# The MLP's down product of a hybrid layer as seven Strassen products of quadrants, on one Trainium2 core

### Which function is being tuned?

```python
def sq_relu_mlp(h, w_up, w_down):
    return jnp.square(jax.nn.relu(h @ w_up)) @ w_down      # (512,1024)@(1024,4096), (512,4096)@(4096,1024)
...
        y = sq_relu_mlp(h, w_mlp_up[l], w_mlp_down[l])
        x = x + gt_f * rms_norm(y, g_post_mlp[l])
```

### What does the change do?

With A the weights in quadrants (rows of the hidden width, halves of 512 output columns) and B the activations in quadrants (halves of the hidden width, halves of the tokens), the product is made by seven products of quadrants. Each of the seven has 16 hidden blocks, taken in 4 groups of 4, and 2 token blocks of 128; a group has 24 matmuls with 512 moving columns. Three products use one weight quadrant as loaded; the four others use sums, which VectorE makes in float32 before the split. Three of these four (S1, S2, S4) are kept in `wsum` and changed in place by one more load each; S3 is made from two loads per chunk inside the ring `raw` of four slots. VectorE also makes sums of activations in place. The first and second copies of partial results go to SBUF. `GROUP` activations are split in a ring of two slots, in the place of four slots of one block.

```diff
+    KHALF = FB // 2
+    GROUP = 4
+    DGROUPS = KHALF // GROUP
+    CHUNKS = 2 * DGROUPS
...
+        wsum = at("wsum", [P, CHUNKS, D], O_YB)
...
+        D_A11, D_A12, D_S1, D_S2, D_S3, D_A22, D_S4 = range(PRODUCTS)
...
+        DOWN_LOADS = ([(D_A11, c, 0, 0, False) for c in range(CHUNKS)] + [(D_A12, c, 1, 0, False) for c in range(CHUNKS)]
+                      + [(D_S1, c, 1, 1, True) for c in range(CHUNKS)] + [(D_S2, c, 0, 0, True) for c in range(CHUNKS)]
+                      + [(D_S3, c, 0, r, r == 1) for c in range(CHUNKS) for r in range(2)]
+                      + [(D_A22, c, 1, 1, False) for c in range(CHUNKS)] + [(D_S4, c, 1, 0, True) for c in range(CHUNKS)])
+        ADDED = [(p, c) for p, c, _, _, added in DOWN_LOADS if added]
...
+        HSUM_ORDER = (D_S1, D_S3, D_S2, D_A22)
...
+            def load_part(n):
+                p, c, upper, right, _ = DOWN_LOADS[n]
+                if n >= RING:
+                    q, d, _, _, added = DOWN_LOADS[n - RING]
+                    if added:
+                        sp_eng.wait_ge(wadd_ready, ADDED.index((q, d)) + 1)
+                    else:
+                        sp_eng.wait_ge(w_lo_ready, split_count(U_DOWN + CHUNKS * q + d))
+                sp_eng.dma_start(raw[:, n % RING, :].rearrange("p (k n) -> p k n", k=2),
+                                 w_dn_part(upper, right, c)).then_inc(raw_in[n % RING], 16)
...
+            def hidden_hi(a):
...
+                    act.wait_ge(unit_done, U_DOWN + 2 * a - 2)
...
+                A(hd_hi[:, a % 2, :, :], hid_part(upper, late, g), ACT.Copy).then_inc(hd_hi_ready, 1)
...
+            def split_lo_down(i):
+                dve.wait_ge(w_hi_ready, split_count(U_DOWN + i))
+                V.tensor_tensor(w_lo[:, i % RING, :], chunk_f32(i), f(w_hi[:, i % RING, :]), ALU.subtract).then_inc(w_lo_ready, 1)
+
+            def add_part(i):
+                p, c = divmod(i, CHUNKS)
+                if (p, c) in ADDED:
+                    n = load_place(p, c, True)
+                    dve.wait_ge(raw_in[n % RING], landed_count(n))
+                    if p == D_S1:
+                        dve.wait_ge(rows_in[c], rows_before(c) + 16)
+                    elif p == D_S3:
+                        dve.wait_ge(raw_in[(n - 1) % RING], landed_count(n - 1))
+                    V.tensor_tensor(chunk_f32(i), chunk_f32(i), raw[:, n % RING, :], ALU.add).then_inc(wadd_ready, 1)
...
+            for a in range(2, DGROUPS * PRODUCTS):
+                p, g = divmod(a, DGROUPS)
+                hidden_lo(a)
+                split_lo_down(2 * a)
+                add_part(2 * a + 2)
...
+                split_lo_down(2 * a + 1)
+                add_part(2 * a + 3)
...
+                if p <= D_S2:
+                    hidden_sum(p, g)
...
+            for t in range(2):
+                dve.wait_ge(d_summed, summed_count(D_A12, t))
+                z_gain(t, 0, d_p1[:, t, :])
+                dve.wait_ge(y_sq, 3 * TB + 3 * t + 3)
+                z_gain(t, 1, ps[:, DR1 + t, :])
+                z_rows(t, 2 * t + 2)
+            for t in range(2, TB):
+                dve.wait_ge(d_summed, summed_count(D_S3, t - 2))
+                dve.wait_ge(z_out, 2 * (t - 2) + 2)
+                z_gain(t, 1, d_p5[:, t - 2, :])
+            for t in range(2, TB):
+                down_add(d_u2, D_S4, t - 2)
+                dve.wait_ge(d_summed, summed_count(D_S4, t - 2))
+                z_gain(t, 0, d_u2[:, t - 2, :])
+                z_rows(t, t + 5)
...
+            def down(a, tb, ks):
+
+                p, g = divmod(a, DGROUPS)
+                for k in ks:
+                    i = 2 * a + k // 2
+                    if k % 2 == 0:
+                        pe.wait_ge(w_lo_ready, split_count(U_DOWN + i))
+                    cs = slice(k % 2 * HALF, (k % 2 + 1) * HALF)
+                    mm = mm3(ps[:, D_BANK[p] + tb, :], hd_hi[:, a % 2, k, tb * P:(tb + 1) * P],
...
```

More of the change, by code:

```diff
@@ L192, in hybrid_layer_kernel @@
         cf = at("cf", [P, 2, SEQ], O_GS)
-        hd_hi = at("hd_hi", [P, RING, SEQ], O_HM, f32r)
-        hd_lo = at("hd_lo", [P, RING, SEQ], O_HM + 8 * KIB, f32r)
-        y2 = at("y2", [P, D], O_MR)
+        hd_hi = at("hd_hi", [P, 2, GROUP, TOK], O_HM, f32r)
+        hd_lo = at("hd_lo", [P, 2, GROUP, TOK], O_HM + 8 * KIB, f32r)
+        wsum = at("wsum", [P, CHUNKS, D], O_YB)
+        d_p1 = at("d_p1", [P, 2, HALF], O_MB)
+        d_u2 = at("d_u2", [P, 2, HALF], O_MB + 4 * KIB)
+        d_p5 = at("d_p5", [P, 2, HALF], O_MB + 8 * KIB)
+        y2 = at("y2", [P, 2, D], O_MR)
         junk2 = at("junk2", [P, D], O_GS)
@@ L223, in hybrid_layer_kernel @@
         xr_in3 = sem("xr_in3")
[L224 to L237, removed]
+        rows_in0 = sem("rows_in0")
+        rows_in1 = sem("rows_in1")
+        rows_in2 = sem("rows_in2")
+        rows_in3 = sem("rows_in3")
+        rows_in4 = sem("rows_in4")
+        rows_in5 = sem("rows_in5")
+        rows_in6 = sem("rows_in6")
+        rows_in7 = sem("rows_in7")
+        rows_in8 = sem("rows_in8")
+        rows_in9 = sem("rows_in9")
+        rows_in10 = sem("rows_in10")
+        rows_in11 = sem("rows_in11")
+        rows_in12 = sem("rows_in12")
+        rows_in13 = sem("rows_in13")
         raw0_in0 = sem("raw0_in0")
@@ L254, in hybrid_layer_kernel @@
         bmod_in = sem("bmod_in")
+        wadd_ready = sem("wadd_ready")
         gbc_in = sem("gbc_in")
@@ L447, in hybrid_layer_kernel, with load_place, landed_count, rows_before @@
         TX2, TX1, TX3, TX4 = range(4)
+        D_A11, D_A12, D_S1, D_S2, D_S3, D_A22, D_S4 = range(PRODUCTS)
+        DR1, DR3, DR2 = 2, 4, 6
+        D_BANK = (DR1, DR3, DR2, DR1, DR1, DR1, DR2)
+        WSUM_SLOT = (2, 6, 0, 4, 1, 5, 3, 7)
+        DOWN_LOADS = ([(D_A11, c, 0, 0, False) for c in range(CHUNKS)] + [(D_A12, c, 1, 0, False) for c in range(CHUNKS)]
[3 more added lines that the diff above has]
+        ADDED = [(p, c) for p, c, _, _, added in DOWN_LOADS if added]
+        def load_place(p, c, added):
+            return [(q, d, more) for q, d, _, _, more in DOWN_LOADS].index((p, c, added))
+        def landed_count(n):
+            return raw_count(U_DOWN) + 16 * (n // RING)
+        def rows_before(b):
+            return 16 * len(range(b, NB * len(GROUPS), M0_BUFS))
+        def chunk_f32(i):
+            p, c = divmod(i, CHUNKS)
+            return wsum[:, WSUM_SLOT[c], :] if p in (D_S1, D_S2, D_S4) else raw[:, load_place(p, c, False) % RING, :]
+        def w_dn_part(upper, right, c):
+            k = KHALF * upper + 2 * c
+            return w_dn_v[:, k:k + 2, right * HALF:(right + 1) * HALF]
+        def hid_part(upper, late, g):
+            k = KHALF * upper + GROUP * g
+            return hid[:, k:k + GROUP, late * TOK:(late + 1) * TOK]
+        HD_PART = {D_A11: (0, 0), D_A12: (1, 0), D_S1: (0, 0), D_S2: (0, 0), D_S3: (0, 1), D_A22: (0, 0), D_S4: (1, 1)}
+        HSUM_ORDER = (D_S1, D_S3, D_S2, D_A22)
+        def wait_down(eng, p, tb):
+            if tb == 0:
+                eng.wait_ge(prod_done, PRODUCTS * NPAIR + p + 1)
+            else:
+                eng.wait_ge(unit_done, U_DOWN + CHUNKS * (p + 1))
+        def hsum_count(p, g):
+            return 4 + DGROUPS * HSUM_ORDER.index(p) + g + 1
+        def copied_count(p, tb):
+            return 2 * (D_A11, D_S1, D_S2).index(p) + tb + 1
+        def summed_count(p, tb):
+            return 2 * (D_S3, D_A12, D_S4).index(p) + tb + 1
+        SUMMED_WITH = {D_S3: D_S1, D_A12: D_A11, D_S4: D_S2}
         def over_pairs(eng, step):
@@ L588, in _ @@
                 sp_eng.sem_inc(loads_begun, 1)
[L589 to L592, removed]
+                load_part(j)
+            load_wsum(0)
+            load_wsum(1)
+            sp_eng.wait_ge(prod_done, PRODUCTS * (NPAIR - 1) + AFTER_P1)
+            load_wsum(2)
+            load_wsum(3)
+            sp_eng.wait_ge(prod_done, PRODUCTS * (NPAIR - 1) + AFTER_P2)
+            load_wsum(4)
+            load_wsum(5)
+            load_part(RING)
+            sp_eng.wait_ge(prod_done, PRODUCTS * (NPAIR - 1) + AFTER_P3)
+            load_wsum(6)
+            load_wsum(7)
+            for n in range(RING + 1, len(DOWN_LOADS)):
+                load_part(n)
             for t in range(TB):
@@ L937, in hidden_f1, with down_hi, down_copy @@
                 A(hid[:, ds(NCONV + 2 * n, 1), :], cf[:, 0:1, :], ACT.Square).then_inc(hid_ready, 1)
[L939 to L949, removed]
+            def hidden_hi(a):
+                p, g = divmod(a, DGROUPS)
+                if a == 0:
+                    act.wait_ge(prod_done, PRODUCTS * (NPAIR - 1) + AFTER_P6)
+                elif a == 1:
+                    act.wait_ge(prod_done, PRODUCTS * (NPAIR - 1) + AFTER_P5)
+                else:
+                    act.wait_ge(unit_done, U_DOWN + 2 * a - 2)
+                upper, late = HD_PART[p]
+                if p in HSUM_ORDER:
+                    act.wait_ge(tx_f32, hsum_count(p, g))
+                else:
```

(186 more changed lines are left out.)

54 lines of the change are left out of this document (20 added, 34 removed).

### What did one profiled run look like?

The page is one execution under the profiler, slowest core; times in us unless marked ns, Lnnn a source line. Parts: engine busy times, 40 slices in busy tenths (PEclk is TensorE's granted clock), DMA queues, the critical chain, the costliest instruction groups (busy, mean ns, idle before and its releaser), DMA issues.

```text
span 824.2 us, 12511 instructions
## 1 busy us (share of the span) xinstructions
PE 815.0 (99%) x4292; PEld 704.3 (85%) x4292; DVE 507.1 (62%) x672; ACT 440.4 (53%) x655; POOL 29.1 (4%) x30
## 2 busy tenths in 40 slices
PE   8999999999999999999999999999999999999997
PEld 8887888888888888888888899999999888888885
DVE  4776666665585655665784688777776533333335
ACT  6557777776664443444243657666676632233332
POOL 1640000000000000000000000000000000000000
PEclk8999999999999999999999999999999999999999
DMA  9951433326096666676437031333333423322302
GB/s 320 348 159 33 118 109 108 107 78 182 26 271 190 201 188 178 193 204 178 128 127 231 1 103 52 103 102 102 103 109 119 155 103 102 99 82 99 102 1 102
DMA packets 132895, 109.52 MB, mean 133 GB/s; under 512 B 4460, under 2 KB 117252, under 8 KB 132868
## 3 DMA queue, kind: packets, MB, share of 16 engines
q1 hardware_dynamic: 132772, 109.12, 44.3%
q10 hardware_dynamic: 64, 0.02, 0.0%
q0 software_dynamic: 32, 0.02, 0.0%
HBM read 107.04 MB, written 2.10 MB: 132 GB/s over the span
## 4 chain that ended last, share of the span: by engine, by line
PE 94%; DVE 2%; ACT 1%; DMA 1%; issue 1%; SPq 0%; ACTq 0%; DVEq 0%
PE ps L438 31%; PE ps L439 30%; PE ps L440 30%; PE ps L1488 1%; DMA graw<-in_w_gate_i_dram 1%; PE ps L1509 0%; DMA erows<-in_b_mod_dram 0%; PE ps L1653 0%; PE ps L1496 0%; DVE sp L1075 0%; PE ps L1522 0%; DVE w_lo L1143 0%; PE ps L1625 0%; PE ps L1626 0%; PE ps L1535 0%
## 5 line engine op out<-in xcount | busy, mean ns | idle before, releaser
L438 PE MATMUL ps<-ht_hi,w_hi 128*128 128x512 f32 x448 | 175.5, 392 | 0.0
L439 PE MATMUL ps<-ht_lo,w_hi 128*128 128x512 f32 x448 | 174.7, 390 | 0.0
L440 PE MATMUL ps<-ht_hi,w_lo 128*128 128x512 f32 x448 | 174.4, 389 | 0.0
L1051 DVE TENSOR_TENSOR w_lo<-raw,w_hi 128x1024 fp32r<-128x1024 f32 x100 | 121.9, 1223 | 57.0 <-ACT w_hi L653 55.1
L653 ACT ACTIVATE w_hi<-raw 128x1024 fp32r<-128x1024 f32 x96 | 100.4, 1050 | 32.6 <-PE ps L440 30.9
L438 PEld LDWEIGHTS ps<-ht_hi,w_hi 128*128 128x128 f32 x448 | 84.3, 188 | 18.7 <-issue 1.0
L438 PE MATMUL ps<-w_hi,hd_hi 128*128 128x512 f32 x256 | 99.6, 389 | 0.0
L439 PE MATMUL ps<-w_lo,hd_hi 128*128 128x512 f32 x256 | 99.6, 389 | 0.0
L440 PE MATMUL ps<-w_hi,hd_lo 128*128 128x512 f32 x256 | 99.6, 389 | 0.0
L440 PEld LDWEIGHTS ps<-ht_hi,w_lo 128*128 128x128 f32 x448 | 84.3, 188 | 17.8
L439 PEld LDWEIGHTS ps<-ht_lo,w_hi 128*128 128x128 f32 x448 | 84.3, 188 | 17.1
(11 more groups left out here) (234 smaller groups left out, 1504.0 us busy)
## 6 DMA issues: line engine op xcount, KB each, us to landing
raw<-in_w_in_dram SPq DMA_DIRECT2D x48, 512.0 KB, 4.8
modraw<-in_w_mod_dram SPq DMA_DIRECT2D x32, 512.0 KB, 4.0
raw<-in_w_mlp_down_dram SPq DMA_DIRECT2D x32, 512.0 KB, 3.3
up_raw<-in_w_mlp_up_dram SPq DMA_DIRECT2D x56, 256.0 KB, 3.5
mod_raw<-in_w_mod_dram SPq DMA_DIRECT2D x32, 256.0 KB, 7.3
xs<-in_x_dram SPq DMA_DIRECT2D x8, 512.0 KB, 5.7
raw<-in_w_a_out_dram SPq DMA_DIRECT2D x8, 512.0 KB, 5.3
raw<-in_w_b_out_dram SPq DMA_DIRECT2D x8, 512.0 KB, 5.6
```

Of the source, the lines that this page charges most:

```text
L438: nc.tensor.matmul(dst, l_hi, r_hi, start=first, stop=False, skip_group_check=chained)
L439: nc.tensor.matmul(dst, l_hi, r_lo, start=False, stop=False, skip_group_check=chained)
L440: return nc.tensor.matmul(dst, l_lo, r_hi, start=False, stop=last, skip_group_check=chained)
L1051: V.tensor_tensor(w_lo[:, slot, :], raw[:, slot, :], f(w_hi[:, slot, :]), ALU.subtract).then_inc(w_lo_ready, 1)
```

### How fast was the old version?

| what | value |
|---|---|
| times of three runs | 825.58, 826.06, 826.78 us |
| span of the profiled execution | 824.2 us |
| TensorE matmuls busy | 815.0 us (99%) |
| VectorE busy | 507.1 us (62%) |
| ScalarE busy | 440.4 us (53%) |
| chain that ended last, share of TensorE | 94% |
| highest DMA rate in one of 40 slices of the span | 348 GB/s |
| end of the last matmul to end of the span | 818.6 to 824.2 us |

### What did the forecast say?

The prediction took TensorE to bound the down product before the change, with VectorE and S3's load waits adding time after it: 826.1 - 21.7 + 11.5 + 2 + 31 + 6 = 855 us, range 842 to 868.

### Did it help?

Run time went up by 4.1%.

The changed kernel took 859.74 us (median of 4 runs, 858.83 to 860.67), the kernel before 826.42 us (median of 4 runs beside them, 825.58 to 827.05): a ratio of 1.0406, 95% interval 1.0391 to 1.042, so 33.3 us slower. The profiled execution spans 858.7 us against 824.2 us, 34.5 us more.

The account below looks back on a forecast made before the run.

Parts of the forecast that it names:

- the main cause: In S3, base loads start only after the split two chunks before, with VectorE and soon TensorE idle: +31 us.
- 5.2 us for a pair of loads: In S3, the time taken for two loads together to land, twice in each of three steps.
- The lower bound: In S3, the least time for two loads together: 3.7 us, from 1 MB at 348 GB/s plus an issue.
- The saving of 21.7 us: In the down product, TensorE alone would save 96 matmuls of 0.226 us each: 21.7 us.
- VectorE's steps of six operations: Last of A12, all of S1 and S2: nine steps of 6.8 us, 1.4 us over TensorE's group, +11.5 us.
- Steps of five operations: In the VectorE loop, steps of five operations take 5.7 us each, about +2 us in all.
- The end: Behind the last matmul, VectorE's owed norms and sums take about 11.5 us instead of 5.6, +6 us.
- the sum began the product at full pace: The forecast's sum of terms, 855 us, had no term for the hand-over from up to down product.
- A fall of the clock: In S3, a lower granted clock after the idle stretches could add some us; not in the sum.

### Why was the prediction right?

The direction, the range (842 to 868 us) and the main cause held; the time was 4.7 us above the 855 us given. The terms are compared by the spans of the profiled executions, which differ by 34.5 us where the terms add up to 28.8. The seven products are named as in the diff and run in its order: A11, A12, S1, S2, S3, A22, S4. Each has four groups of 24 matmuls, 5.44 us a group where TensorE does not wait.

**The main cause of the outcome is when S3's loads may start.** Each chunk of S3, the one weight sum made from two fresh loads, holds two of four buffer slots. Its first load may start only when VectorE has split the chunk two before it, the second is queued behind the first, and VectorE's next instruction is the sum that waits for both. The trace shows six such waits of 5.25 to 5.50 us, 32.0 us together, with TensorE idle behind them: three groups of 24 matmuls took 16.4 to 16.7 us in the place of 5.44. With two more slots and all the work kept, the kernel took 836.06 us in the place of 859.74; with the second load left out, 826.57 us. I had said 5.2 us for a pair of loads (from 3.3 us for one, between bounds of 3.7 and 6.6) and +31 us in all; it was 5.3 us, 32.0 us of waits, and those three groups cost 33.2 us. That 5.2 came so near is in part luck: it was picked between the bounds, which leave 22 to 40 us for six waits. The lower bound was also added up wrongly: 1 MB at 348 GB/s is 3.0 us, which with one issue of 0.33 us gives 3.3 us, and 3.7 only with two. Not counted was the fourth, 7.28 us, 1.8 us too long: A22's first chunk is loaded into a slot that S3 frees late, so its split waited 3.23 us, and TensorE waited 1.56 us for a sum of partial results that VectorE makes behind this split. With one load per S3 chunk that group took 5.44 us.

**The saving of 21.7 us is real.** It is 96 matmuls fewer at 0.2266 us; A12 ran at exactly that pace, and A22 and S4 but for 0.1 us.

**VectorE's steps of six operations.** Said: where VectorE has six operations in a step, it takes 6.8 us against the 5.4 us of TensorE's group; nine such steps, +11.5 us. Measured: 6.81 us in seven of the eight groups of S1 and S2 and 6.54 us in one, +10.7 us. The ninth step, S2's last, delays the first group of S3, which took 6.40 us where S3 had no waits for loads, +1.0 us; so +11.7 us in all. With the sums of these two products made over 16 of 1024 columns all eight took 5.44 us and the kernel 10.1 us less. The pace of 1.14 us per operation was read from starts; with the duration of 1.22 us the step would have come out as 7.3 us and the term at about 17 us.

**Steps of five operations: said +2 us in all, measured about 0.5 us** (two groups of 5.67 and 5.68 us in S3 with its waits for loads out of the way), and nothing in S4. A step of 5.67 us against 5.44 us is 0.23 us too long, and four of them, 0.9 us, fit into the lead that VectorE had from A22, where it stood idle for 1.80 and 0.75 us in two steps.

**The end: said +6 us for the norms and sums that VectorE still owes behind the last matmul, measured +5.1 us.** VectorE reached the first of the last two token blocks at 849.50 us, 1.3 us after the last matmul, and needed 3.3 us for each.

**What failed: the sum began the product at full pace.** It held no term for the hand-over from the up product to the down product, and the third group of A11, the first product, took 9.80 us: +4.7 us in A11, the largest of the errors; the others, taken by stage, nearly cancel: S1 and S2 cost 10.7 us where 11.5 was said (-0.8), S3 and all behind it up to the last matmul 35.2 where 33 was said (+2.2), the end 5.1 for 6 (-0.9), and the first matmul started 0.5 us later. Of the eight loads that bring `wsum`, six were put ahead of the fifth load of the ring of four slots and two more ahead of the sixth; the DMA engines ran at 356 to 410 GB/s for 15 us, and the ring's loads, which had taken 3.3 us to land, took 7.5 in the median and 11.4 at most. With the eight spread out the kernel took 856.58 us and A11 21.94 us. The order of the loads was there to be read before: twelve loads of 512 KB, the ring's sixth the last of them, are 6.3 MB, by estimate 18 us at the 348 GB/s of the busiest slice before. Issued from 636.7 us on they would have landed at about 654.8 us, while TensorE wants the chunk of the sixth load, split, at about 657.9 us. That gives a stage with hardly any margin, though not the size of the loss: the sixth load landed at 658.0 us and TensorE went on at 660.39.

**A fall of the clock "could add some us": in S3 it did not, in A11 it did.** TensorE's timeline in A11 of the changed kernel:

```profile
660.39 0.50 PE L444 MATMUL ps<-w_hi,hd_hi 128*128 128x512 f32 x1 [2.37 <-DVE w_lo L1557]
...
661.46 0.63 PE L445 MATMUL ps<-w_lo,hd_hi 128*128 128x512 f32 x1
661.88 0.63 PE L446 MATMUL ps<-w_hi,hd_lo 128*128 128x512 f32 x1
...
664.84 0.39 PE L444 MATMUL ps<-w_hi,hd_hi 128*128 128x512 f32 x1
665.07 0.40 PE L445 MATMUL ps<-w_lo,hd_hi 128*128 128x512 f32 x1
```

After 2.37 us of idle time the matmuls from 661.46 to 664.84 us start about 0.42 us apart, then 0.23 again: eight intervals at the lower level of 1.2 GHz, 3.38 us in the place of 1.81, so 1.6 us of A11's loss. TensorE waited for nothing from there to the end of A11. In S3 the mean granted clock was 0.76 of full speed, so part of the stretch ran at 1.2 and part at 2.4 GHz, yet VectorE waited six times for loads there and never for TensorE, so the slower matmuls only filled time in which TensorE would have been idle.

### What carries over to other kernels?

A ring of slots hides a load only if the slot was freed a whole load time before the data are needed. Count it in the order of the consumer's instructions: a slot freed by the instruction just before the one that waits hides nothing, and a product that needs two slots per chunk halves the ring. Two more slots, which let the loads start a chunk earlier, gave 23.7 us back here. When TensorE loses an eighth of its matmuls, add up the other engines' operations per group against the shorter group, by starts and not by durations, and stage by stage: here VectorE had 19% more busy time in the whole kernel (601.0 us after 507.1), but in two stages six operations in a step, where a group of TensorE has time for 4.8. Prefetches that nobody needs soon go behind the loads that the next group waits for; that gave 3.2 us here, of 4.5 won at first, since some later loads came late in turn.

### What did the runs show of the hardware?

Loads of the down weights ran at 356 to 410 GB/s for 15 us on this core, with this kernel on one core alone. The 348 GB/s of the kernel before is the mean of a slice of 20.6 us; in slices of 0.5 us that kernel reaches 401 GB/s too. The Trainium skill, DMA: Bandwidth & Descriptors, Specifications, gives about 358 GB/s as the limit of HBM per core, and further down, under Bandwidth, calls it what each core gets when both cores that share the memory stream. The trace of this case shows more than 358 in nearly every half microsecond of that stretch, so as a limit for one core alone the figure does not hold here.

One load of 512 KB, issued by SyncE, took 3.3 us to land in the median of the kernel before, and in S3 a pair issued behind each other held VectorE for 5.25 to 5.50 us. The same page of the Trainium skill, Anatomy of one DMA, fits 2.0 us plus the bytes at 436 GB/s, for loads issued by GpSimd. Worked out from it, an estimate for one load is 3.2 us, which the trace is near to, though on another path; for the pair it would give 4.4 us, less than measured here.

A 128x1024 float32 operation of two tensors on VectorE lasted 1.21 to 1.23 us, but operations that wait for nothing started 1.135 us apart, in the kernel before and in the changed one. The time for a group of operations is read from the starts.
